# A two-layer decoder step on eight cores: the gate's silu by tanh, and the norms' inverse roots by a power on POOL

## The chip, the cores and the metric

The kernel runs on all eight cores of one Trainium2 chip. Every core executes the same program on its own share of the data: one of the eight prompts (2048 tokens) and 16 of the 128 samples (one new token each). There is no exchange between cores. The metric is the device time of the slowest core in microseconds (us); less is better.

A core's engines run side by side, each through its own queue in order: TensorE (PE; its weight loads are listed as PEld), VectorE (DVE), ScalarE (ACT), GpSimd (POOL) and SyncE (SP). POOL and SP also issue the DMA transfers. Engines wait for each other by semaphores.

## The reference

The reference is one inference step of a trunk of two layers. With `rms_norm(x, g) = x * rsqrt(mean(x^2) + 1e-5) * g`:

```python
# layer A: chunked spatial-gating MLP, d 1024, width 2048, chunks of 128 tokens
xn = rms_norm(h, norm_g)
u, v, gate = split(xn @ w_in, 3)
v = rms_norm(v, v_norm_g)
z = (lower triangle of w_s, per group of 256 columns) @ v + b_s     # mixes tokens of a chunk
h = h + (u * z * silu(gate)) @ w_out
# layer B: sliding-window attention, 16 query heads, 4 key/value heads of 64, window 128, sinks
k, v = split(rms_norm(h, kv_norm) @ w_kv, 2); k = rotary(k)
q, gate = split(rms_norm(h, norm_b) @ w_in_b, 2); q = rotary(q)
p = softmax([q k^T / 8 within the window, sink])[without the sink]
h = h + ((p @ v) * silu(gate)) @ w_out_b
y = rms_norm(h, final_norm)
```

Outputs are y for prompts and samples, the key/value windows they leave, and the samples' normalised v rows. For the samples, the window comes from a cache.

## The kernel before

**How the order comes about.** The program is written out in one order by hand, in Python loops. A small helper class, `FW`, records who wrote and read each tile and puts the semaphore waits in front of each instruction; each engine gets its instructions in the order in which the program text names them. So an instruction that waits holds up all that the text later gives to its engine.

**Layer A** (`layer_a_block`) goes through the prompt in four blocks of four chunks of 128 tokens; a fifth pass with one chunk does the samples. `front_stats` loads a chunk of x, squares and sums it on ACT (L338), takes the inverse root (`rstd_from_ss`, L340) and scales x (L341, ACT). `front_T` transposes it (PE L349, DVE L352). Then PE makes v (L375); ACT squares and copies it out (L378, L381); DVE sums (L386); `rstd_from_ss` follows (L388), and DVE scales the mixing matrix (L390). Sixteen column groups follow: PE makes gate, u and z (L411, L414, L417), ACT the Silu (L421), DVE two products (L423, L431), POOL the last product (L436). Before the output projection (L446, DVE adds at L449, POOL writes h to `h1s`) `next_front` starts the next block's first two chunks, with the transposes of the first. In the sample pass, the loads of four of layer B's weights are issued on POOL after v's norm, into buffers from which layer A's v weights were read. `barrier_all` stands ahead of the sample pass and behind it.

**Layer B** is a loop with the index i over 16 prompt tiles of 128 tokens and one sample tile, with three tiles in work at once. In one turn: `stage_b1` of tile i+1 (PE transposes L595, DVE L598 and L601); scores of tile i for key heads 0 and 1 (`attn_scores`: PE L695 to L699 into two PSUM banks, exponentials on ACT, L704); `og_transpose` of tile i-1 (PE L767, ACT L769); `stage_b2` of tile i+1 (PE: keys and values L610, queries L632, gate L645; ACT copies; rotary steps on DVE; a key copy on POOL, L628; the gate's Silu on ACT, L648); `layer_b_tail` of tile i-1 (PE L673, DVE residual adds L676, ACT sum of squares L680, `rstd_from_ss` L682, DVE L683, output DMA on POOL); `attn_pv` (L715) and the scores of heads 2 and 3; `stage_a` of tile i+2 (ACT sum of squares L587, `rstd_from_ss` L589, ACT scaled copy L590); `stage_b3` (PE transposes L655 and L663, ACT key copies L658 and L660, DVE L666); `attn_og` (DVE L752 to L759, POOL product L762, whose result the next turn's `og_transpose` reads). Three PSUM buffers `pp` for projections and transposes, and two banks `pS` for scores, are used in turn.

The sample tail (after the loop) has a Silu of its own (L843), attention against the cache, and `layer_b_tail` for the sample tile.

`rstd_from_ss` is one DVE step (x/width + eps, L254) and two on ACT: Ln (L256) and Exp with the scale -0.5 (L258). `mhalf` and `.half` don't exist before the change; the two tiles `egb` (128x512, float32) are allocated and not used.

Of the kernel before, what the change touches and what calls it, by code (L numbers as in the profile page):

```python
# [6 lines left out]
F32 = mybir.dt.float32  # L7
BF16 = mybir.dt.bfloat16
AF = mybir.ActivationFunctionType
ALU = mybir.AluOpType  # L10
# [8 lines left out]
EPS = 1e-5  # L19
# [183 lines left out]
def build_program():  # L203
# [43 lines left out]
    with contextlib.ExitStack() as es:  # L247
        fw = FW(nc, es)
        FWREF[0] = fw
        pe, act, dve, pool, sp = fw.pe, fw.act, fw.dve, fw.pool, fw.sp  # L250
        V, S, G, P_ = nc.vector, nc.scalar, nc.gpsimd, nc.tensor

        def rstd_from_ss(ss_ap, tmp_t, out_t, n, width):
            fw.op(dve, lambda: V.tensor_scalar(out=tmp_t[0:n, 0:1], in0=ss_ap, scalar1=1.0 / width, scalar2=EPS,  # L254
                                               op0=ALU.mult, op1=ALU.add), reads=[tmp_t.src], writes=[tmp_t])
            fw.op(act, lambda: S.activation(out=tmp_t[0:n, 0:1], in_=tmp_t[0:n, 0:1], func=AF.Ln),  # L256
                  reads=[tmp_t], writes=[tmp_t])
            fw.op(act, lambda: S.activation(out=out_t[0:n, 0:1], in_=tmp_t[0:n, 0:1], func=AF.Exp, scale=-0.5),  # L258
                  reads=[tmp_t], writes=[out_t])

        def body():
            identb = fw.sb("identb", [128, 128], BF16, dma=True)
# [12 lines left out]
            tmx = fw.sb("tmx", [128, 1], F32)  # L275
            rsx = fw.sb("rsx", [128, 1], F32)
            tmx.src = ssx
            ssv = fw.sb("ssv", [128, 4], F32)
            ssv1 = fw.sb("ssv1", [128, 1], F32)
            tmv = fw.sb("tmv", [128, 1], F32)  # L280
            rsv = fw.sb("rsv", [128, 1], F32)
            tmv.src = ssv1

            WSH = [fw.sb(f"WSH{i}", [128, 8, 512], BF16, dma=True) for i in range(4)]
            with contextlib.ExitStack() as ea:
# [21 lines left out]
                def next_pa():  # L307
# [10 lines left out]
                      reads=[xs[0]], writes=[btile])  # L318
# [159 lines left out]
            with contextlib.ExitStack() as eb:  # L478
# [126 lines left out]
                def stage_b2(ti, nt, par, sample):  # L605
                    sgt = sgt2[ti % 2]
# [35 lines left out]
                    if not sample:  # L642
                        for cb in range(2):
                            pq = next_pp()
                            fw.group([lambda k=k: P_.matmul(pq[0:nt, :], hbT[:, k, 0:nt], WQG[2 + cb][:, k, :],  # L645
                                                            start=(k == 0), stop=(k == 7)) for k in range(8)],
                                     reads=[hbT, WQG[2 + cb]], writes=[pq])
                            fw.op(act, lambda: S.activation(out=sgt[0:nt, cb * 512:(cb + 1) * 512], in_=pq[0:nt, :],  # L648
                                                            func=AF.Silu), reads=[pq], writes=[sgt])

                def stage_b3(ti, nt):
                    qT = qT2[ti % 2]
# [67 lines left out]
                def attn_finish(ti):  # L720
                    sgt = sgt2[ti % 2]
                    for b in range(3):
                        h0 = 7 * b
                        nh = min(7, 16 - h0)
                        fw.op(dve, lambda: V.tensor_tensor(out=den[:, h0:h0 + nh].unsqueeze(2), in0=po[b][:, 0:nh, 64:65],
                                                           in1=esink[:, h0:h0 + nh].unsqueeze(2), op=ALU.add),
                              reads=[po[b], esink], writes=[den])
                    fw.op(dve, lambda: V.reciprocal(out=rden[:], in_=den[:]), reads=[den], writes=[rden])
                    for b in range(3):
                        h0 = 7 * b  # L730
                        nh = min(7, 16 - h0)
                        fw.op(dve, lambda: V.tensor_tensor(out=on[:, h0:h0 + nh, :], in0=po[b][:, 0:nh, 0:64],
                                                           in1=rden[:, h0:h0 + nh].unsqueeze(2).broadcast_to([128, nh, 64]),
                                                           op=ALU.mult), reads=[po[b], rden], writes=[on])
                    fw.op(pool, lambda: G.tensor_tensor(out=og[:], in0=on[:].rearrange("p h d -> p (h d)"), in1=sgt[:],
                                                        op=ALU.mult), reads=[on, sgt], writes=[og])
                    pT = next_pT()
                    fw.group([lambda m=m: P_.transpose(pT[:, m, :], og[:, m * 128:(m + 1) * 128], identb[:]) for m in range(8)],
                             reads=[og, identb], writes=[pT])
                    fw.op(act, lambda: S.activation(out=ogT[:], in_=pT[:], func=AF.Copy), reads=[pT], writes=[ogT])  # L740

                def rows(ti):
                    if ti == NT:
# [21 lines left out]
                def og_transpose():  # L765
                    pT = next_pT()
                    fw.group([lambda m=m: P_.transpose(pT[:, m, :], og[:, m * 128:(m + 1) * 128], identb[:]) for m in range(8)],  # L767
                             reads=[og, identb], writes=[pT])
                    fw.op(act, lambda: S.activation(out=ogT[:], in_=pT[:], func=AF.Copy), reads=[pT], writes=[ogT])  # L769

                stage_a_load(0, 128, *rows(0))
                stage_a(0, 128)
# [224 lines left out]
```

How the kernel before makes its waits and increments, by code:

```python
    def _wait(self, issuer, comp, deps):  # L125
        for h, v in deps.items():
            if h is self.pe and comp is self.pe:
                continue
            if issuer.seen.get(h, 0) < v:
                issuer.h.wait_ge(h.sem, v)
                issuer.seen[h] = v
# [9 lines left out]
    def op(self, eng, fn, reads=(), writes=()):  # L141
        if self.muted:
            return None
        deps = self._deps(eng, reads, writes)
        self._wait(eng, eng, deps)
        ins = fn()
        ins.then_inc(eng.sem, 1)
        self._commit(eng, reads, writes, 1)
        return ins
# [24 lines left out]
    def barrier_all(self):  # L174
        if self.muted:
            return None
        holders = self.engs + self.dma_holders
        for e in self.engs:
            for h in holders:
                if h is e:
                    continue
                if h.cnt > 0 and e.seen.get(h, 0) < h.cnt:
                    e.h.wait_ge(h.sem, h.cnt)
                    e.seen[h] = h.cnt
# [18 lines left out]
def build_program():  # L203
# [723 lines left out]
                            in0=osb[rows].rearrange("p b (m r) -> p r m b", r=2)[:, r],  # L927
                            in1=sgT[rows], op=ALU.mult), reads=[osb, sgT], writes=[ogT])
                    layer_b_tail(NT, 128, hb, ysm[:, :], NS)
        try:
            body()
        except StopBuild:
            pass
        for h in fw.engs + fw.dma_holders:
            if h is not sp and h.cnt > 0 and sp.seen.get(h, 0) < h.cnt:
                sp.h.wait_ge(h.sem, h.cnt)
                sp.seen[h] = h.cnt
    return nc
```

## Time and profile before

| what | value |
|---|---|
| median of 3 runs | 1169.89 us (1167.43 to 1172.62) |
| the profiled execution, span of its slowest core | 1168.6 us |
| spans of the eight cores in it | 1157.6 to 1168.6 us |
| PE busy | 901.1 us (77%) |
| ACT busy | 489.4 us (42%) |
| DVE busy | 370.1 us (32%) |
| POOL busy | 204.8 us (18%) |

The span runs from the first to the last instruction of the slowest core (core 7), whose trace is the one read here. Of the time that lies around the span in that execution the profile has no record, so the span stands for it; the median of the runs is 1.3 us above it. A matmul's end is modelled, so a busy PE is not a PE at its peak. The granted clock is the share of TensorE's full clock (2.4 GHz) that it was given in a stretch; 0.50 is 1.2 GHz. Lines such as L256 are lines of the kernel.

### The profile page before, as it was taken

How to read it: one execution, taken by the hardware profiler on the slowest of the kernel's cores; microseconds unless marked ns; L12 is line 12 of the kernel's file. 1: busy time of each engine (PE TensorE's matmuls, PEld its weight loads, DVE VectorE, ACT ScalarE, POOL GpSimd, SP SyncE). 2: the span in 40 equal slices, each digit the busy share in tenths (PEclk: the TensorE clock that was granted, in tenths of full speed). 3: DMA queues.
4: the chain of work that ended last, by engine and by line, in shares of the span. 5: the costliest groups of instructions: out<-in, count | busy, mean ns of one | idle time of the engine just before them, and what ended most of it. 6: DMA issues, size and time to landing. Idle time of an engine off the chain costs nothing.

```text
span 1168.6 us, 16379 instructions; the slowest of 8 cores (1157.6 to 1168.6 us)
## 1 busy us (share of the span) xinstructions
PE 901.1 (77%) x5374; PEld 458.1 (39%) x5374; DVE 370.1 (32%) x863; ACT 489.4 (42%) x970; POOL 204.8 (18%) x229
## 2 busy tenths in 40 slices
PE   0699899989999899984836877777778777776433
PEld 0244444444444344432612444443444343433221
DVE  0123322332233223311412344333333334334223
ACT  2361318120821164101414656565555555555221
POOL 5003200320023001310332233111111111111100
PEclk9899899999999899987967888888887889888555
DMA  9999541003200220012979243111111111135000
GB/s 145 185 185 158 78 162 55 1 1 126 91 1 1 79 103 1 2 46 100 131 149 117 19 55 55 38 37 37 37 38 37 38 37 37 37 82 127 37 1 3
DMA packets 57859, 77.90 MB, mean 67 GB/s; under 512 B 22544, under 2 KB 46640, under 8 KB 57568
## 3 DMA queue, kind: packets, MB, share of 16 engines
q0 software_dynamic: 46288, 44.18, 21.8%
q1 hardware_dynamic: 11488, 32.69, 10.3%
q8 instruction: 44, 0.72, 0.2%
q14 instruction: 39, 0.32, 0.1%
HBM read 85.86 MB, written 21.95 MB: 92 GB/s over the span
## 4 chain that ended last, share of the span: by engine, by line
PE 68%; ACT 9%; DMA 7%; DVE 7%; issue 4%; POOL 4%; DVEq 0%; ACTq 0%; POOLq 0%; SPq 0%
PE ps_pa L446 11%; PE ps_pa L411 10%; PE ps_pa L375 10%; PE ps_pa L414 10%; PE ps_pp L673 6%; PE ps_pp L632 5%; PE ps_pp L645 4%; DMA sb_WSH<-w_in_a 4%; PE ps_pp L610 3%; POOL sb_og L762 3%; DMA sb_mcur<-mcur 3%; ACT L256 2%; ACT sb_PT L704 2%; ACT sb_ysB L680 2%; DVE sb_qT L666 2%
## 5 line engine op out<-in xcount | busy, mean ns | idle before, releaser
L375 PE MATMUL ps_pa<-sb_WSH,sb_xT 128*128 128x512 bf16 x544 | 128.9, 399 | 11.5 <-DMA sb_WSH<-w_in_a 10.0
L436 POOL TENSOR_TENSOR sb_yT<-sb_zzb,sb_usg 128x512 bf16<-128x512 bf16 (+1 forms) x80 | 80.5, 1007 | 319.7 <-DVE sb_zzb L431 300.1
L411 PE MATMUL ps_pa<-sb_xT,sb_WA 128*128 128x512 bf16 (+1 forms) x640 | 130.9, 347 | 1.0 <-issue 0.6
L414 PE MATMUL ps_pa<-sb_xT,sb_WA 128*128 128x512 bf16 (+1 forms) x640 | 130.7, 347 | 0.0
L446 PE MATMUL ps_pa<-sb_WO,sb_yT 128*128 128x512 bf16 x544 | 126.3, 397 | 4.7 <-POOL sb_yT L436 4.7
L421 ACT ACTIVATE sb_sgb<-ps_pa 128x512 bf16<-128x512 f32 (+1 forms) x80 | 42.6, 533 | 189.6 <-PE ps_pa L411 178.8
L423 DVE TENSOR_TENSOR sb_usg<-ps_pa,sb_sgb 128x512 bf16<-128x512 f32 (+1 forms) x80 | 48.9, 611 | 149.3 <-PE ps_pa L417 140.2
L704 ACT ACTIVATE sb_PT<-ps_pS 128x512 bf16<-128x512 f32 x124 | 71.6, 594 | 39.0 <-PE ps_pS L699 37.2
L375 PEld LDWEIGHTS ps_pa<-sb_WSH,sb_xT 128*128 128x128 bf16 x544 | 54.6, 102 | 79.9 <-issue 23.8
L446 PEld LDWEIGHTS ps_pa<-sb_WO,sb_yT 128*128 128x128 bf16 x544 | 55.1, 102 | 74.1 <-issue 15.5
L414 PEld LDWEIGHTS ps_pa<-sb_xT,sb_WA 128*128 128x128 bf16 x640 | 57.9, 98 | 60.4
L411 PEld LDWEIGHTS ps_pa<-sb_xT,sb_WA 128*128 128x128 bf16 x640 | 55.5, 98 | 47.7 <-issue 1.2
L338 ACT ACTIVATE sb_xsn<-sb_xs 128x1024 bf16<-128x1024 f32 x17 | 17.8, 1047 | 129.5 <-DMA sb_xs<-xp 60.5
L673 PE MATMUL ps_pp<-sb_WOB,sb_ogT 128*128 128x512 bf16 x272 | 67.1, 404 | 6.0 <-DVE sb_ogT L925 4.8
L695 PE MATMUL ps_pS<-sb_mprev,sb_identb 128*128 128x512 bf16 x60 | 27.7, 461 | 53.2 <-ACT sb_PT L704 53.2
L632 PE MATMUL ps_pp<-sb_WSH,sb_hbT 128*128 128x512 bf16 x272 | 62.0, 381 | 0.0
L349 PE MATMUL ps_pa<-sb_identb,sb_xsn 128*128 128x128 bf16 x136 | 13.2, 255 | 57.0 <-ACT sb_xsn L341 57.0
L449 DVE TENSOR_TENSOR sb_hsA<-ps_pa,sb_hsA 128x512 f32<-128x512 f32 x34 | 23.5, 692 | 105.0 <-PE ps_pa L446 105.0
L762 POOL TENSOR_TENSOR sb_og<-sb_on,sb_sgt 128x1024 bf16<-128x1024 bf16 x16 | 33.7, 2109 | 117.3 <-DVE sb_on L759 69.0
L378 ACT ACTIVATE sb_vraw<-ps_pa 128x512 bf16<-128x512 f32 x68 | 40.3, 593 | 25.6 <-PE ps_pa L375 22.1
L595 PE MATMUL ps_pp<-sb_identb,sb_hsn 128*128 128x128 bf16 x136 | 15.2, 280 | 43.3 <-ACT sb_hsn L590 23.9
L680 ACT ACTIVATE sb_ysB<-sb_hsB 128x1024 f32<-128x1024 f32 x17 | 18.0, 1057 | 72.9 <-DVE sb_hsB L676 72.9
(156 smaller groups left out, 1331.0 us busy)
## 6 DMA issues: line engine op xcount, KB each, us to landing
h1s<-sb_hsA POOLq DMA_DIRECT2D x17, 512.0 KB, 3.0
sb_hsB<-h1s SPq DMA_DIRECT2D x17, 512.0 KB, 4.3
sb_WA<-w_in_a POOLq DMA_DIRECT2D x8, 1024.0 KB, 73.3
sb_xs<-xp SPq DMA_DIRECT2D x16, 512.0 KB, 5.6
sb_hsA<-xp SPq DMA_DIRECT2D x16, 512.0 KB, 3.8
yp<-sb_ysB POOLq DMA_DIRECT2D x16, 512.0 KB, 4.8
sb_WSH<-w_in_a POOLq DMA_DIRECT2D x4, 1024.0 KB, 30.4
sb_WO<-w_out_a POOLq DMA_DIRECT2D x2, 2048.0 KB, 109.4
```

The source lines that it names most:

```text
L375: fw.group([lambda k=k: P_.matmul(pvb[0:nt, :], xTc[c][:, k, 0:nt], wt[:, k, :], start=(k == 0), stop=(k == 7)) for k in range(8)], reads= ...
L411: fw.group([lambda k=k: P_.matmul(pg[:, 0:N], wg[:, k, co:co + 128], xT[:, k, 0:N], start=(k == 0), stop=(k == 7)) for k in range(8)], rea ...
L414: fw.group([lambda k=k: P_.matmul(pu[:, 0:N], wu[:, k, co:co + 128], xT[:, k, 0:N], start=(k == 0), stop=(k == 7)) for k in range(8)], rea ...
L421: fw.op(act, lambda: S.activation(out=sg_[:, 0:N], in_=pg[:, 0:N], func=AF.Silu), reads=[pg], writes=[sg_])
L423: fw.op(dve, lambda: V.tensor_tensor(out=us_[:, 0:N], in0=pu[:, 0:N], in1=sg_[:, 0:N], op=ALU.mult), reads=[pu, sg_], writes=[us_])
L436: fw.op(pool, lambda: G.tensor_tensor(out=yT[:, cc, 0:N], in0=zz_[:, 0:N], in1=us_[:, 0:N], op=ALU.mult), reads=[zz_, us_], writes=[yT])
L446: fw.group([lambda cc=cc: P_.matmul(pob[0:nt, :], yT[:, cc, c * 128:c * 128 + nt], WO[db][:, cc, :], start=(cc == 0), stop=(cc == 15)) for ...
L632: fw.group([lambda k=k: P_.matmul(pq[0:nt, :], hbT[:, k, 0:nt], WQG[cb][:, k, :], start=(k == 0), stop=(k == 7)) for k in range(8)], reads ...
L645: fw.group([lambda k=k: P_.matmul(pq[0:nt, :], hbT[:, k, 0:nt], WQG[2 + cb][:, k, :], start=(k == 0), stop=(k == 7)) for k in range(8)], r ...
L673: fw.group([lambda m=m: P_.matmul(pob[0:nt, :], ogT[:, m, 0:nt], WOB[db][:, m, :], start=(m == 0), stop=(m == 7)) for m in range(8)], read ...
L704: fw.op(act, lambda: S.activation(out=ptb[:], in_=psb[:], func=AF.Exp, scale=0.125), reads=[psb], writes=[ptb])
L762: fw.op(pool, lambda: G.tensor_tensor(out=og[:], in0=on[:].rearrange("p h d -> p (h d)"), in1=sgt[:], op=ALU.mult), reads=[on, sgt], write ...
```

## The change

The norms' inverse root no longer goes through Ln and Exp on ACT: both steps, the scale with eps and a power with the exponent -0.5 (as a tensor, `mhalf`), are given to POOL. This holds for all four callers of `rstd_from_ss`. In layer B, the prompt tiles' gate uses silu(x) = 0.5 * x * (1 + tanh(x/2)): ACT takes tanh(x/2) into `egb`, DVE forms (tanh + 1) * x, and the factor 0.5 is put on the copy that follows the transposes of the gated output. Layer A's Silu (L421) and the sample tail's (L843) stay as they are.

```diff
         def rstd_from_ss(ss_ap, tmp_t, out_t, n, width):
-            fw.op(dve, lambda: V.tensor_scalar(out=tmp_t[0:n, 0:1], in0=ss_ap, scalar1=1.0 / width, scalar2=EPS,
-                                               op0=ALU.mult, op1=ALU.add), reads=[tmp_t.src], writes=[tmp_t])
-            fw.op(act, lambda: S.activation(out=tmp_t[0:n, 0:1], in_=tmp_t[0:n, 0:1], func=AF.Ln),
-                  reads=[tmp_t], writes=[tmp_t])
-            fw.op(act, lambda: S.activation(out=out_t[0:n, 0:1], in_=tmp_t[0:n, 0:1], func=AF.Exp, scale=-0.5),
-                  reads=[tmp_t], writes=[out_t])
+            fw.op(pool, lambda: G.tensor_scalar(out=tmp_t[0:n, 0:1], in0=ss_ap, scalar1=1.0 / width, scalar2=EPS,
+                                                op0=ALU.mult, op1=ALU.add), reads=[tmp_t.src], writes=[tmp_t])
+            fw.op(pool, lambda: G.tensor_tensor(out=out_t[0:n, 0:1], in0=tmp_t[0:n, 0:1], in1=tmp_t.half[0:n, 0:1],
+                                                op=ALU.pow), reads=[tmp_t, tmp_t.half], writes=[out_t])
...
+            mhalf = fw.sb("mhalf", [128, 1], F32)
+            fw.op(pool, lambda: G.memset(mhalf[:], -0.5), writes=[mhalf])
+            tmx.half = mhalf
...
+            tmv.half = mhalf
...
-                            fw.op(act, lambda: S.activation(out=sgt[0:nt, cb * 512:(cb + 1) * 512], in_=pq[0:nt, :],
-                                                            func=AF.Silu), reads=[pq], writes=[sgt])
+                            eg_ = egb[cb]
+                            fw.op(act, lambda: S.activation(out=eg_[0:nt, :], in_=pq[0:nt, :], func=AF.Tanh, scale=0.5),
+                                  reads=[pq], writes=[eg_])
+                            fw.op(dve, lambda: V.scalar_tensor_tensor(out=sgt[0:nt, cb * 512:(cb + 1) * 512], in0=eg_[0:nt, :],
+                                                                      scalar=1.0, in1=pq[0:nt, :], op0=ALU.add,
+                                                                      op1=ALU.mult), reads=[pq, eg_], writes=[sgt])
...
-                    fw.op(act, lambda: S.activation(out=ogT[:], in_=pT[:], func=AF.Copy), reads=[pT], writes=[ogT])
+                    fw.op(act, lambda: S.activation(out=ogT[:], in_=pT[:], func=AF.Copy, scale=0.5), reads=[pT], writes=[ogT])
```

## Rows read from the trace of the kernel before

**Rows 1.** The chain that ended last, shares of the span by engine

```profile
PE 68%; ACT 9%; DMA 7%; DVE 7%; issue 4%; POOL 4%; DVEq 0%; ACTq 0%; POOLq 0%; SPq 0%
```

**Rows 2.** Groups by line: line, engine, operation, count | busy us, mean ns | idle before, releaser

```profile
L256 ACT ACT_TABLE_LOAD x19 | 24.4, 1283 | 10.4 <-DVE sb_tmx L254 5.7 <-DVE sb_tmv L254 4.7
L648 ACT ACT_TABLE_LOAD x16 | 20.5, 1283 | 9.3 <-PE ps_pp L645 9.3
```

**Rows 3.** Timeline, one tile: start us, us, engine, line, operation, out<-in, count [idle before]

```profile
760.38 0.19 ACT L680 ACTIVATION_READ_ACCUMULATOR sb_ysB<-sb_hsB 128x1 f32 x1
760.66 0.15 DVE L254 TENSOR_SCALAR sb_tmv<-sb_ssv 128x1 f32<-128x1 f32 x1 [1.40 <-ACT sb_ysB L680]
760.90 1.28 ACT L256 ACT_TABLE_LOAD   x1 [0.34 <-DVE sb_tmv L254]
762.19 0.20 ACT L256 ACTIVATE sb_tmv<-sb_tmv 128x1 f32<-128x1 f32 x1
762.60 1.07 ACT L704 ACTIVATE sb_PT<-ps_pS 128x512 bf16<-128x512 f32 x2
762.79 1.28 DVE L683 SCALAR_TENSOR_TENSOR sb_ysB<-sb_hsB,sb_rsv,sb_gfrow 128x1024 f32<-128x1024 f32 x1 [1.97 <-ACT sb_rsv L258]
763.32 0.38 PE L695 MATMUL ps_pS<-sb_mprev,sb_identb 128*128 128x512 bf16 x1 [3.56 <-ACT sb_PT L704]
764.68 0.61 POOL L169 DMA_DIRECT2D yp<-sb_ysB  x1 [13.83 <-DVE sb_ysB L683]
```

**Rows 4.** Windows: stretch, length, busy us of five engines, granted clock, DMA share, GB/s

```profile
656.40:1065.10 408.70, 308.95 (x1963) 165.83 (x1961) 161.30 (x463) 239.96 (x449) 71.91 (x75) 0.86 0.22 47
713.50:742.00 28.50, 21.12 (x145) 11.36 (x143) 11.74 (x34) 17.68 (x34) 9.15 (x11) 0.94 0.42 57
918.40:949.10 30.70, 23.69 (x140) 12.51 (x140) 11.43 (x34) 16.90 (x32) 4.30 (x4) 0.78 0.12 35
787.00:788.00 1.00, 0.99 (x14) 0.70 (x12) 0.49 (x1) 0.36 (x1) 0.00 (x0) 1.00 0.00 0
792.00:793.00 1.00, 1.00 (x4) 0.46 (x3) 0.30 (x1) 0.23 (x2) 0.14 (x1) 0.50 0.00 0
```

**Rows 5.** Timeline, ACT in the first attention tile

```profile
646.45 1.28 ACT L704 ACT_TABLE_LOAD   x1
```

**Rows 6.** Groups by line and shape, two of POOL's

```profile
L762 POOL TENSOR_TENSOR sb_og<-sb_on,sb_sgt 128x1024 bf16<-128x1024 bf16 x16 | 33.7, 2109 | 117.3 <-DVE sb_on L759 69.0 <-PE ps_pS L699 27.3 <-ACT sb_PT L704 21.0
L436 POOL TENSOR_TENSOR sb_yT<-sb_zzb,sb_usg 128x128 bf16<-128x128 bf16 x16 | 6.8, 426 | 12.0 <-DVE sb_zzb L426 7.3 <-DVE sb_usg L423 4.5
```

**Rows 7.** Timeline, change from layer A's first block to its second

```profile
135.51 1.15 POOL L436 TENSOR_TENSOR sb_yT<-sb_zzb,sb_usg 128x512 bf16<-128x512 bf16 x1 [2.52 <-DVE sb_tmx L254]
137.33 1.15 ACT L341 ACTIVATE sb_xsn<-sb_xs,sb_rsx 128x1024 bf16<-128x1024 f32 x1
```

**Rows 8.** Timeline, `stage_a` in the tile of rows 3

```profile
765.94 0.19 ACT L587 ACTIVATION_READ_ACCUMULATOR sb_hsn<-sb_hsB 128x1 f32 x1
767.07 1.15 ACT L590 ACTIVATE sb_hsn<-sb_hsB,sb_rsx 128x1024 bf16<-128x1024 f32 x1
```

**Rows 9.** Waits of PE, 656 to 1070 us: total us, times, longest

```profile
PE ps_pp L767 <- POOL sb_og L762: 21.6, 15, 2.4
```

**Rows 10.** Timeline, the gate in the next tile

```profile
781.58 1.28 ACT L648 ACT_TABLE_LOAD   x1 [0.67 <-PE ps_pp L645]
785.07 0.69 DVE L676 TENSOR_TENSOR sb_hsB<-ps_pp,sb_hsB 128x512 f32<-128x512 f32 x1 [2.96 <-PE ps_pp L673]
```

**Rows 11.** Timeline, sample pass of layer A

```profile
557.91 0.90 POOL L169 DMA_DIRECT2D sb_WSH<-w_kv  x1 [15.16 <-PE ps_pa L375]
564.59 0.16 DVE L386 TENSOR_REDUCE sb_ssv<-sb_ssv 128x1 f32<-128x4 f32 x1 [11.10 <-ACT sb_vraw L378]
```

**Rows 12.** The chain that ended last in order of time, around the layer change

```profile
592.75 3.40 DMA h1s<-sb_hsA
600.09 32.32 DMA sb_mcur<-mcur
```

**Rows 13.** First line of the page

```profile
span 1168.6 us, 16379 instructions; the slowest of 8 cores (1157.6 to 1168.6 us)
```

More of the change, by code:

```diff
@@ L768, in og_transpose @@
                              reads=[og, identb], writes=[pT])
-                    fw.op(act, lambda: S.activation(out=ogT[:], in_=pT[:], func=AF.Copy), reads=[pT], writes=[ogT])
+                    fw.op(act, lambda: S.activation(out=ogT[:], in_=pT[:], func=AF.Copy, scale=0.5), reads=[pT], writes=[ogT])
                 stage_a_load(0, 128, *rows(0))
```

## Prediction

> **What bounds the kernel now.** Read first the chain of work that ended last: TensorE (PE) holds 68% of it, ScalarE (ACT) 9%, so PE sets the end, and what another engine does counts only where PE waits for it [rows 1]. Then read ACT's costliest groups: 35 of its instructions at L256 and L648 are table loads of 1283 ns, because the gate's Silu and the norms' Ln and Exp take turns [rows 2]. Whether a load costs time is seen only in the order of one tile of layer B. There ACT ends the final norm's sum of squares at 760.57 (760.38 + 0.19), waits for DVE's scale step, loads a table at 760.90, runs Ln and Exp, and starts the exponentials of the third head group only at 762.60. PE can't write the fourth group's scores before those have read the banks: it starts at 763.32, after 3.56 us of idling [rows 3]. So a final norm that only the output needs stands in ACT's queue ahead of work for which PE waits.
>
> **The norms' roots leave ACT (the main term).** Each `rstd_from_ss` loses one DVE and two ACT steps and gains two POOL steps. In the tile, 2.03 us pass from the end of the sum (760.57) to the exponentials (762.60). Afterwards ACT goes straight on; for the step from one instruction to the next I take 0.10 us, as the handoffs here. Gain 1.93 us: 1.28 for the load, 0.65 for the wait with Ln and Exp [rows 3]. Layer B has 14 tiles of this form between 656.40 and 1065.10 [rows 4]: 14 x 1.93 = 27.0. The first attention tile has no final norm yet, but a load at 646.45 before its exponentials, and one for its Silu: with PE's own gate matmuls as the floor I take 1.6 of the 2.56 [rows 5]. The last attention tile has no load (no Silu before it): 0.65. In the sample tail the Silu follows the last prompt norm on ACT directly: 0.65. Sum 29.9.
>
> By the row a load costs 1.28 us, and Ln follows it without a pause (762.18 to 762.19) [rows 3]. The Trainium skill, "ScalarE: Activation LUTs", section "What ACT_TABLE_LOAD costs", adds a drain of about 1.38 us, 2.66 in all. By that the 14 tiles would give 19 us more, some 1116 us. The stretch of 2.03 us is measured whole and holds no such drain, so the row decides.
>
> **What the POOL pair costs.** No row shows a power, nor a one-element operation of two inputs on POOL. Its products take 0.43 us for 128 elements and 1.15 for 512 [rows 6, 7]: 1.9 ns an element over a start of about 0.18. For the power I bound 0.1 us (under a product's start) to 2.1 (the dearest product, L762) [rows 6] and take 0.3: the tile has one element per partition, so the 128-element row is the nearest. With 0.15 for the scale step and three handoffs of 0.13 (0.09 between ACT and DVE [rows 3], a little more for POOL), the pair's latency is L = 0.85 us, or 0.55 + the power.
>
> Who waits for it? (1) *Layer A's three block changes:* the pair stands behind POOL's last product, which ends at 136.66; the copy that PE waits for started at 137.33 [rows 7]. The copy comes up to 0.2 us later: +0.5 in all (bounds -0.3 and, at 2.1 us, +5.7). (2) *The final norm:* DVE's L683 (1.28) waits, and behind it POOL's own output DMA (0.61) [rows 3]; PE doesn't. (3) *The next tile's norm* (`stage_a`): from the end of its sum (766.13) to its scaled copy (767.07) the old path took 0.94 [rows 8], so 0.85 is no loss. Behind the copy are the transposes, the key copies and two groups of scores, all ahead of the gated output's transposes in PE's queue; there PE waits for POOL's product 21.6/15 = 1.44 us a tile [rows 9]. So the copy may come 1.44 later at no cost. But POOL must also be free: counted from the end of the final norm's sum it holds L, waits for L683, issues its DMA and is free at L + 2.1; the next sum ends at 3.6; the copy is due at 3.6 + 0.94 + 1.44 = 6.0. So 2L + 2.1 <= 6.0: **L up to about 2.0 us costs nothing, and each us beyond costs two in a tile.**
>
> **The gate.** Tanh takes Silu's place on ACT at the same size; two DVE steps of 512 elements are added per tile, about 0.69 each, as the residual add of that size. The Silu load was hidden: loaded at 781.58, both Silus are done at 784.2, and ACT then waits for the residual add, which starts with PE's data at 785.07 [rows 10]. Without the load the second tanh ends about 783.8 (PE's gate matmuls are the floor) and the second DVE step about 784.7, 0.35 before the add is due. So 0; if that cover were gone, 0.4 x 15 = 6. The halving rides on a copy's scale: 0.
>
> **The layer change.** In the sample block the pairs now stand on POOL ahead of four weight DMAs. The first went out at 557.91, when PE let go of its buffer; now it waits for the sum of v, reduced at 564.59, or 1.3 earlier as the block's first norm saves a load [rows 11]. So the first issue moves by some 6 us and the transfers with it, and the write of h that ends the barrier (592.75 to 596.15) stands behind them in POOL's queue [rows 12]. That takes back the 1.3 us gained in the block: 0 (bounds -1.4 and +3). Behind the barrier the first norm waits for POOL's memsets; this and the first tile are covered by the mask's load, 32 us until 632.4 [rows 12]. At the kernel's start weights are awaited anyway.
>
> **The clock.** After 3.8 us of idle PE the granted clock, 1.00 at 787 us, was 0.50 (1.2 GHz) at 792; tiles range from 28.5 us at 0.94 to 30.7 at 0.78, 29.2 on average (408.7/14) [rows 4]. The idling shrinks from 3.56 to about 1.6 us. If all tiles ran as the one at 0.94: 14 x 0.7 = 9.7; a second pause per tile, before the next transposes, stays. I take half, 5 (bounds 0 and 9.7).
>
> **Sum:** 29.9 - 0.5 + 5 = 34.4 off the span of 1168.6 [rows 13] gives 1134.2. The span is 1.3 under the median of the runs (1169.89), which spread by 2.7 about it; so 1135.
>
> **The rivals.** (a) *Slower: the power is dear.* Place: two pairs per tile on POOL. Price: 2 x (L - 2.0) in 15 tiles, L - 0.9 at three block changes. Loss meets gain at 34 = 30 (L - 2.0) + 3 (L - 0.9), L = 2.9, a power of 2.4 us; at 3 us it is 1134 + 54, about 1189. Against: POOL's 1024-element product takes only 2.1. For: no row shows that a power costs like a product. Between 1.4 and 2.4 us it eats a part: at 2.1, 1160.
> The Trainium skill, "GPSIMD Engine Reference", section "Engine selection", speaks against elementwise steps on POOL: about twice VectorE's time with two inputs. Here that is +0.15 on L and nothing on the sum.
> (b) *The loads stay.* If no table holds both Tanh and Exp, a tile loads one before tanh (hidden, as now) and one before the exponentials. Then a tile gains 0.65 only: 14 x 0.65 + 0.65 + 0.65 - 0.5 = 9.9, with 1 for the clock 1158 (span) or 1159. For: Silu needed its own. Against: the load before Ln at 760.90 serves the Exps at 762.60 too, so tables are chosen for what follows [rows 3]. No row shows Tanh. The Trainium skill, "ScalarE: Activation LUTs", section "Table sets: the hidden batching unit", lists tanh beside exp in one set, which speaks against this rival.
>
> **How the numbers follow.** Forecast (power up to 1.4 us, clock term within its bounds): 0.76, 1126 to 1147. Power of 1.4 to 2.4 us: 0.08, 1135 to 1168. Loads stay: 0.07, 1159. Power dearer, slower: 0.06, above 1175. Something else that leaves it unchanged: 0.03. The range 1123 to 1153 holds the first case, with the spread of the runs, and about half of the second. Half a percent (6 us) is about what a measurement can tell from no change: faster 0.90, same 0.04, slower 0.06.
>
> **What would show it.** Right: no table loads at L256 or in layer B's tiles; exponentials 0.1 us after the final norm's sum; tiles near 26.9 us; about 1.6 us of PE idling before the fourth scores; a power of 0.2 to 0.5 us. Wrong: a power above 1.4 us, with PE's transposes waiting for the scaled copy; loads at L704; the residual add late behind the gate's second step; a later end of the barrier.

## The result, and the profile after

The changed kernel takes **1114.15 us** (median of 4 runs, 1113.34 to 1114.92), the kernel before, beside it, 1171.26 (1167.43 to 1173.92): a ratio of **0.9506, interval 0.948 to 0.9532**. That is 57 us less where the prediction said 35 (1135, range 1123 to 1153): the sign was right, the size too small by 22 us. In several of the runs below, pairs of cores ran at a lower clock than the rest; a figure called "of the undisturbed cores" is the span of the others (1152 to 1174 us in the kernel before), and a tile's length is always read on such a core.

The first three views of the changed kernel answer to [rows 13], [rows 1] and [rows 2]: the page's first line, the chain by engine, and the groups by line (busy us, mean ns, then the engine's idle time ahead of them).

```profile
span 1113.3 us, 16406 instructions; the slowest of 8 cores (1099.1 to 1113.3 us)
...
PE 70%; DMA 7%; DVE 7%; issue 5%; POOL 5%; ACT 5%; DVEq 0%; ACTq 0%; POOLq 0%; SPq 0%
...
L256 POOL TENSOR_TENSOR sb_rsx<-sb_tmx,sb_mhalf 128x1 f32<-128x1 f32 x34 | 18.9, 555 | 5.3 <-POOL sb_tmx L254 0.4
L254 POOL TENSOR_SCALAR sb_tmx<-sb_ssx 128x1 f32<-128x1 f32 x34 | 6.3, 186 | 41.8 <-ACT sb_xsn L340 25.1 <-ACT sb_hsn L589 15.0
L319 ACT ACT_TABLE_LOAD x1 | 1.3, 1283 | 9.8 <-DMA sb_xs<-bs 9.8
L497 ACT ACT_TABLE_LOAD x1 | 1.3, 1283 | 22.5 <-POOL sb_kTz L536 22.5
L849 ACT ACT_TABLE_LOAD x1 | 1.3, 1283 | 0.0
L878 ACT ACT_TABLE_LOAD x1 | 1.3, 1283 | 3.2 <-PE ps_pS L873 3.2
```

ACT's share of the chain fell from 9% to 5%. The last four rows are all table loads that are left, none in layer B's tiles. A power of one element per partition takes 0.55 us on POOL, three times the scale step.

Next the timeline of one tile of the changed kernel, as in [rows 3] (start, us, engine, line; in brackets the idle time before).

```profile
825.88 0.19 ACT L686 ACTIVATION_READ_ACCUMULATOR sb_ysB<-sb_hsB 128x1 f32 x1
825.97 1.07 ACT L710 ACTIVATE sb_PT<-ps_pS 128x512 bf16<-128x512 f32 x2
826.70 0.38 PE L701 MATMUL ps_pS<-sb_mprev,sb_identb 128*128 128x512 bf16 x1 [1.43 <-ACT sb_PT L710]
829.14 0.62 POOL L169 DMA_DIRECT2D yp<-sb_ysB  x1 [2.03 <-DVE sb_ysB L689]
829.84 0.18 POOL L254 TENSOR_SCALAR sb_tmx<-sb_ssx 128x1 f32<-128x1 f32 x1
830.17 0.56 POOL L256 TENSOR_TENSOR sb_rsx<-sb_tmx,sb_mhalf 128x1 f32<-128x1 f32 x1
830.88 1.15 ACT L592 ACTIVATE sb_hsn<-sb_hsB,sb_rsx 128x1024 bf16<-128x1024 f32 x1 [1.32 <-POOL sb_rsx L256]
832.28 0.61 PE L597 MATMUL ps_pp<-sb_identb,sb_hsn 128*128 128x128 bf16 x8 [2.52 <-DVE sb_rden L761]
```

The exponentials start 0.10 us ahead of the sum's end, where they came 2.03 behind it; PE's pause before the fourth scores is 1.43 us instead of 3.56. A second pause, which the kernel before has too, has grown: ahead of the next tile's transposes (L597) PE idles 2.52 us here, against 1.65 in a tile of before (the next row). The row names DVE, but the transposes start 0.25 us behind the scaled copy's end (830.88 + 1.15 = 832.03), and that copy waited 1.32 us for the power.

```profile
739.10 0.61 PE L595 MATMUL ps_pp<-sb_identb,sb_hsn 128*128 128x128 bf16 x8 [1.65 <-DVE sb_den L752]
```

Where the gain lies, on all cores: layer B's 16 gated products (POOL's L768, the attention's output times the gate; L762 before) cut the span in three. On the mean of eight cores the first of them starts at 648.7 us (before 651.5), the 15 tiles to the last take 25.43 us each (before 28.86), and 78.2 us follow it (before 79.2). So **51.4 us lie in the tiles**, 2.8 ahead of them and 1.0 behind, 55 on the mean of the cores. The part ahead of the tiles scatters: it is 646.2 to 648.0 us in e12, e13, e14 and e16 below, whose layer A is that of the changed kernel. The windows of one good tile in either kernel show what a tile lost besides ACT's wait (stretch, length, PE's busy us, granted clock, DMA); first before, then after, each cut at the third group's exponentials:

```profile
713.50:732.63 19.13, 14.78 (x91) 1.00 0.43 28
732.63:737.56 4.93, 3.69 (x34) 0.65 0.48 124
737.56:742.00 4.44, 2.65 (x20) 1.00 0.27 106
```

```profile
808.94:825.97 17.03, 15.50 (x93) 0.99 0.00 1
825.97:829.86 3.89, 2.40 (x34) 1.00 0.05 12
829.86:834.11 4.25, 1.82 (x14) 0.90 0.75 240
```

The same 34 matmul records behind the pause took 4.93 us at a granted clock of 0.65 and now take 3.89 at 1.00. This is the tile that [rows 4] shows at 0.94 over all, and that I had taken for an undisturbed one.

### The profile page after: what moved, and what is told of

Read it like the earlier page. It is cut to its first block, busy times and chain, and to the rows that moved or that the text cites. A ratio compares the mean times of both kernels' runs of the same rounds, so it can differ in the third digit from the quotient of the medians.

```text
span 1113.3 us, 16406 instructions; the slowest of 8 cores (1099.1 to 1113.3 us)
## 1 busy us (share of the span) xinstructions
PE 879.2 (79%) x5374; PEld 444.6 (40%) x5374; DVE 382.0 (34%) x827; ACT 408.3 (37%) x793; POOL 256.3 (23%) x366
## 4 chain that ended last, share of the span: by engine, by line
PE 70%; DMA 7%; DVE 7%; issue 5%; POOL 5%; ACT 5%; DVEq 0%; ACTq 0%; POOLq 0%; SPq 0%
PE ps_pa L448 12%; PE ps_pa L413 11%; PE ps_pa L416 10%; PE ps_pa L377 10%; PE ps_pp L679 6%; PE ps_pp L634 5%; PE ps_pp L647 5%; DMA sb_WSH<-w_in_a 4%; DMA sb_mcur<-mcur 3%; POOL sb_og L768 3%; PE ps_pp L612 3%; DVE sb_on L765 2%; PE ps_pS L701 2%; ACT sb_PT L710 2%; DVE sb_qT L672 2%
## 5 line engine op out<-in xcount | busy, mean ns | idle before, releaser
L377 PE MATMUL ps_pa<-sb_WSH,sb_xT 128*128 128x512 bf16 x544 | 125.7, 392 | 9.6 <-DMA sb_WSH<-w_in_a 8.1
L448 PE MATMUL ps_pa<-sb_WO,sb_yT 128*128 128x512 bf16 x544 | 129.4, 403 | 4.7 <-POOL sb_yT L438 4.7
L254 POOL TENSOR_SCALAR sb_tmv<-sb_ssv 128x1 f32<-128x1 f32 x34 | 6.4, 190 | 327.3 <-ACT sb_ysB L686 211.2
L597 PE MATMUL ps_pp<-sb_identb,sb_hsn 128*128 128x128 bf16 x136 | 14.4, 270 | 54.1 <-ACT sb_hsn L592 30.3
L768 POOL TENSOR_TENSOR sb_og<-sb_on,sb_sgt 128x1024 bf16<-128x1024 bf16 x16 | 33.9, 2118 | 59.5 <-DVE sb_on L765 56.2
L433 DVE SCALAR_TENSOR_TENSOR sb_zzb<-ps_pa,sb_gvT,sb_btile 128x512 bf16<-128x512 f32 x64 | 47.5, 742 | 0.0
```

The lines of the kernel that those rows point to most:

```text
L377: fw.group([lambda k=k: P_.matmul(pvb[0:nt, :], xTc[c][:, k, 0:nt], wt[:, k, :], start=(k == 0), stop=(k == 7)) for k in range(8)], reads= ...
L433: fw.op(dve, lambda: V.scalar_tensor_tensor(out=zz_[:, 0:N].rearrange("p (c i) -> p c i", c=nch), in0=pz[:, 0:N].rearrange("p (c i) -> p c ...
L448: fw.group([lambda cc=cc: P_.matmul(pob[0:nt, :], yT[:, cc, c * 128:c * 128 + nt], WO[db][:, cc, :], start=(cc == 0), stop=(cc == 15)) for ...
```

## The experiments

Each of these rows is the window from the first to the last gated product on one core, 15 tiles (stretch, length, busy us of PE, PEld, DVE, ACT and POOL, granted clock, DMA share, GB/s).

The kernel before:

```profile
656.40:1088.60 432.20, 323.44 (x2070) 174.03 (x2068) 172.15 (x494) 249.73 (x470) 75.23 (x78) 0.86 0.22 49
```

The changed kernel:

```profile
654.80:1035.60 380.80, 307.06 (x2074) 163.09 (x2072) 187.10 (x493) 201.40 (x385) 97.33 (x136) 0.90 0.26 56
```

e3, the kernel before with PE kept busy in its pause:

```profile
657.90:1072.20 414.30, 336.25 (x2220) 172.44 (x2217) 171.67 (x494) 248.21 (x470) 75.23 (x77) 0.94 0.22 51
```

e4, the changed kernel with two Squares too many:

```profile
651.60:1083.70 432.10, 325.58 (x2074) 175.54 (x2072) 186.55 (x493) 233.81 (x415) 97.28 (x136) 0.85 0.21 49
```

e14, with one:

```profile
650.50:1056.20 405.70, 320.70 (x2074) 168.55 (x2072) 187.03 (x493) 218.38 (x400) 97.32 (x136) 0.87 0.23 52
```

e7, with PE kept busy in the second pause:

```profile
643.50:1023.20 379.70, 317.91 (x2196) 168.75 (x2194) 187.89 (x493) 198.31 (x385) 97.39 (x136) 0.97 0.24 56
```

e8b, with the final norm's Square late:

```profile
643.10:999.50 356.40, 302.96 (x2072) 157.85 (x2070) 183.56 (x493) 200.41 (x385) 104.57 (x135) 0.93 0.26 58
```

e10, the best version:

```profile
655.90:1000.20 344.30, 280.73 (x2053) 148.91 (x2051) 220.05 (x491) 195.50 (x379) 108.95 (x134) 0.99 0.26 60
```

Lengths divided by 15 (those without a row here are read in the same way), with how much later than in the changed kernel the third group's exponentials come (read in each kernel's own timeline):

| kernel | delay, us | tile, us | clock | time, us |
|---|---|---|---|---|
| before | 2.13 | 28.8 | 0.86 | 1171 |
| e2, gate alone | 2.13 | 28.8 | 0.87 | 1170.5 |
| e3, before, PE kept busy | 2.13 | 27.6 | 0.94 | 1150.8 |
| e4, after with delay | 2.30 | 28.8 | 0.85 | 1166 |
| e14, after with half of it | 1.15 | 27.0 | 0.87 | 1141 |
| e1b, norms alone | 1.41 | 27.1 | 0.88 | 1125 to 1140 |
| after | 0 | 25.4 | 0.90 | 1114 |
| e8b, Square late | -1.0 | 23.8 | 0.93 | 1078 to 1092 |

A row's length less PE's busy time is PE's idle time. From before to after, PE's busy time for the same work fell by **16.4 us** (323.44 to 307.06) and its idle time by **35.0** (108.8 to 73.7). Where PE idled, 656 us to 1070 before and to 1020 after (total us, times, longest; the wait for the gated product before, 21.6, is in [rows 9]):

```profile
PE ps_pS L695 <- ACT sb_PT L704: 52.1, 23, 3.8
PE ps_pp L595 <- DVE sb_qT L666: 10.8, 8, 1.4
PE ps_pp L595 <- DVE sb_den L752: 8.7, 5, 1.9
...
PE ps_pp L595 <- ACT sb_hsn L590: 1.7, 1, 1.7
```

```profile
PE ps_pS L701 <- ACT sb_PT L710: 21.1, 19, 1.4
PE ps_pp L597 <- DVE sb_rden L761: 12.6, 5, 2.5
PE ps_pp L597 <- DVE sb_den L758: 11.1, 6, 2.0
...
PE ps_pp L597 <- ACT sb_hsn L592: 7.2, 3, 2.7
PE ps_pp L773 <- POOL sb_og L768: 5.7, 14, 0.7
```

The wait for the exponentials fell by 31.0 us and that for the gated product by 15.9; the pause ahead of the transposes grew by 9.7 (21.2 to 30.9).

### Is it the clock? PE kept busy in its pause, with ACT's wait untouched (e3)

```
attn_pv(i, 1, p1)
+wm = next_pp()
+fw.group([lambda: P_.matmul(wm[:, :], identb[:], mcur[:], start=True, stop=True)
+          for _ in range(10)], reads=[identb, mcur], writes=[wm])
```

> The kernel before with ten matmuls of 128x512 without use (2.1 us at the full clock) in PE's pause of 3.56 us ahead of the fourth group's scores; ACT, DVE, POOL and every wait for ACT are untouched. Clock theory: PE's matmuls behind the pause run at 0.38 and 0.27 us instead of 0.63 and 0.42, a tile is 0.9 to 1.3 us shorter, 1171 - 14 to 19 = 1152 to 1157. Rival (the clock is worth little and the missing gain came from elsewhere): within 3 us of the kernel before, or slower by what the matmuls stand in the way.

Ratio to before 0.9821, interval 0.9789 to 0.9853: **21 us less, with every table load and all of ACT's waits in place**. The timeline of e3:

```profile
785.64 2.32 PE L806 MATMUL ps_pp<-sb_mcur,sb_identb 128*128 128x512 bf16 x10
789.63 0.38 PE L695 MATMUL ps_pS<-sb_mprev,sb_identb 128*128 128x512 bf16 x1 [1.67 <-ACT sb_PT L704]
```

PE still waits until ACT's exponentials are out (2.32 us of matmuls, then 1.67 of idling), but goes on at 0.38 us a mask product (the matmul of L695, which writes the mask into the bank). In the kernel before the second mask product behind the pause reads:

```profile
733.96 0.63 PE L695 MATMUL ps_pS<-sb_mcur,sb_identb 128*128 128x512 bf16 x1
```

The clock theory stands, with its number: 1.2 us a tile. PE's busy time says the same: of the 336.25 us in e3's row the added matmuls hold 34.8, and the rest, 301, is 22 less than before. So the gain is in the speed of PE's own matmuls, and not in a wait that the added ones moved.

### Is it ACT's delay that brings this on? (e4, e14)

```
+for _ in range(2 if ti < NT else 0):          # e14: 1
+    fw.op(act, lambda: S.activation(out=yb[0:nt, :], in_=hb[0:nt, :], func=AF.Square), reads=[hb], writes=[yb])
 fw.op(act, lambda: S.activation(out=yb[0:nt, :], in_=hb[0:nt, :], func=AF.Square, accum_out=...
```

> The changed kernel with two more Squares of 128x1024 without use on ACT, ahead of the final norm's own, so that the third group's exponentials come some 1.95 us later in each of 15 tiles: the delay that the change took away, put back with no table load and no step on DVE. Clock theory: it costs what the change gave, 15 x 3.3 = 49, so 1163. Sizes as forecast (only the delay itself and about 5 us of clock): 15 x 1.95 + 5 = 34, so 1148. If the third group's exponentials were not what sets the tile: 1114 to 1125.

> The changed kernel with one Square without use ahead of the final norm's, 0.97 us of delay in place of 1.95. If the price is proportional (3.4 us for 1.95): 1.7 us a tile, 27.1, so 1139. If the clock gives way only late: 0.97 a tile, 26.4, so 1129.

e4 takes 1165.94 us (1164.75 to 1178.67; ratio to before 0.9984, interval 0.9926 to 1.0042): two idle Squares give back nearly all that the change gained, with no table load and no DVE step; tiles are 28.8 us again. Its two extra Squares delay ACT 2.30 us, not 1.95. e14 takes 1140.67 us (1139.44 to 1151.89; ratio 0.9748, interval 0.9665 to 0.983). The price is **about proportional, 1.4 us of tile for each us of ACT's delay** (3.3 / 2.30, 1.6 / 1.15; 3.4 / 2.13 = 1.6 from before, and 1.7 / 1.41 = 1.2 from e1b, whose other work differs). Its parts are not: by the rows above PE's busy time grows by 13.6 us in e14 and 18.5 in e4, its idle time by 11.3 and 32.8. So that the clock gives way only late is refuted: most of its price is there at half the delay.

### Each half of the change alone (e1, e2)

e1 has the new `rstd_from_ss` and the old gate; e2 the new gate and the old `rstd_from_ss`.

> The norms' roots by the power on POOL, the gate still by Silu. Table loads: if Silu and the exponentials need different tables, as the kernel before suggests, a tile loads one for the gate and one in front of the third head group's exponentials, about 34 loads in all; the exponentials then start 1.3 to 1.4 us after the final norm's sum, against 2.03 before and 0 in the changed kernel. Sizes as forecast (a tile gains what ACT's path loses, 0.65, and little else): 14 x 0.65 + 1.3 and about 1 for the clock, 1171 - 11 = 1160. Clock theory (of the 3.4 us that a tile gained, 1.3 are PE's matmuls behind the pause, which ran at the low clock before): the pause is still about 2.9 us, so the clock still falls and this gain stays away too: 1155 to 1160. Rival (the missing 1.3 us a tile come from something else that the norms' move frees on DVE and ACT): 1171 - 11 - 19 = 1141.

> The norms' roots by the power on POOL with the Silu gate, measured again: in the first measurement the cores were disturbed, but its trace shows 32 loads in layer B, the exponentials 1.30 us after the final norm's sum and a pause of 2.86 us before the fourth scores. A delay of 1.3 us is left of 2.03. If a tile loses time in proportion to ACT's delay, with the 57 us over 2.03 us, 1114 + 57 x 1.3 / 2.0 = 1151. If the clock gives way only with the last of the pause (it falls at 3.56 us of idling, and not at 1.43), the delay costs its own length and no more: 1114 + 15 x 1.3 + 3 = 1136 to 1140.

> The gate by Tanh and the two DVE steps, the norms still by Ln and Exp on ACT. If one table holds Tanh, Ln and Exp, layer B has no loads, the exponentials start about 0.75 us after the final norm's sum, and 1.28 us a tile leave the path: 14 x 1.28 and the clock's share, 1138 to 1153. If no table holds all three (Tanh and Exp share one, Ln and Exp share one, as the two kernels show), there are two loads a tile as before and the time stays within 5 us of the kernel before: 1166 to 1176. In the second case the gain of the change belongs to neither half alone.

e2: ratio 0.9993, interval 0.9972 to 1.0015, nothing. e1 and e1b: undisturbed cores 1125 to 1140 us, 31 to 32 us less on average. In e1b's timeline and groups the load that is left stands on the path:

```profile
778.42 0.19 ACT L682 ACTIVATION_READ_ACCUMULATOR sb_ysB<-sb_hsB 128x1 f32 x1
778.62 1.28 ACT L706 ACT_TABLE_LOAD   x1
779.92 1.09 ACT L706 ACTIVATE sb_PT<-ps_pS 128x512 bf16<-128x512 f32 x2
```

So neither half takes the load away: Silu needs another table than the exponentials, and so, with Tanh in its place, does Ln (e2 still loads 36 times at L256 and at its tanh). The gain of 57 is not a sum of halves (0 and some 31). That the norms alone gain 31 is more than my estimates for "loads stay" (1159 ahead of the result, 1155 to 1160 and then 1151 here); the rivals' figures, 1141 and 1136 to 1140, were nearer. The clock theory's reason for no gain, that the clock still falls at a pause of 2.86 us, fails in size: over e1b's tiles (28.8 - 27.1 = 1.7 each, 26 us) PE's busy time is 314.4 us, 9 less than before, and its idle time 92.0, 17 less. What else the norms' move frees was not tried by itself.

### How much slower may the pair on POOL be? (e5, e12, e13, e15)

The power is issued twice: everywhere (e5), in layer B's norm of the next tile (e12), in the final norm (e13), in layer A and the sample block (e15).

```
+            if getattr(tmp_t, 'twice', False):
+                fw.op(pool, lambda: G.tensor_tensor(out=out_t[0:n, 0:1], in0=tmp_t[0:n, 0:1], ..., op=ALU.pow), ...)
             fw.op(pool, lambda: G.tensor_tensor(out=out_t[0:n, 0:1], in0=tmp_t[0:n, 0:1], ..., op=ALU.pow), ...)
```

> The changed kernel with the power made twice in every norm, so that each pair on POOL takes 0.55 us more, some 1.8 in place of 1.25. By the forecast (up to 2.0 us cost a tile nothing; three block changes of 0.55): 1114 + 2, 1114 to 1118. Rival (the tolerance was counted too wide: in the trace after, PE's transposes start 0.2 us behind the scaled copy, and the wait for POOL's product that stands behind them has shrunk to 0.41 us a tile): 0.14 to 0.55 a tile, 1118 to 1124.

> The changed kernel with the power made twice in layer B's norm of the next tile alone. Forecast's tolerance (1.44 us of wait for the gated product covers it): tiles stay at 25.4 us, 1114. Rival (PE waits for the scaled copy at once, and the clock falls further in the longer pause): tiles of 26.9 us as with all powers doubled, 15 x 1.5 = 23, so 1137.

> The changed kernel with the power made twice in layer B's final norm alone. Forecast (DVE's product and POOL's output DMA wait for it, PE doesn't): tiles of 25.4 us, 1114. Rival (the later DMA holds POOL when the next tile's pair is due, and the tile pays twice): 26.0 us or more, above 1120.

> The changed kernel with the power made twice in layer A and the sample block alone. Forecast (only three block changes wait for a pair, 0.55 each): 1116. By the sum of the run with all powers doubled (39 less the tiles' 23): 1128 to 1130, with PE's waits for the normed rows and for the scaled transposes grown in layer A.

e5: undisturbed cores 1141 to 1152 us, 39 more than after and far beyond forecast and rival, tiles of 26.9. Alone, the next tile's norm costs 0.6 us a tile (26.0; 1122 to 1126 us), the final norm 0.6 as well (26.0; 1124), layer A and the sample block 13 to 15 us (1127.5 and 1129.3 in all, tiles unchanged at 25.4). So the forecast, no cost in a tile, was wrong three times. Of the rivals, that of e12 was too dear (0.6 a tile, not 1.5), and those of e13 (26.0 us, above 1120) and e15 (1128 to 1130) came true. Up to the first gated product e5 and e15 lose the same, 16 us (663.8 against 647.7 on e5's undisturbed cores, 665.2 against 648.7 on the mean of all in e15); the rest is in the tiles, 1.6 us each where both norms are doubled, 5 us in all more than the two alone add up to. That excess was not followed up.

The final norm's 0.6 is the unexpected one, since PE doesn't wait for it. The timeline above has the reason: POOL's output DMA ends at 829.76 and the next tile's pair starts at 829.84, though its sum was there at 829.56. The queue is full; whatever the first pair adds, the second inherits. e13's own timeline agrees: its second power takes 0.69 us of the queue (825.41 to 826.10, with the step between), and the scaled copy waits 2.01 us for its pair in place of 1.32. In layer A, PE's waits come more often in e15, seven times against four and four against one (60 to 600 us: total, times, longest; first e15, core 2, then after, core 3; e15's core 3 has 33.7 and 5.6 in the same two rows):

```profile
PE ps_pa L354 <- ACT sb_xsn L346: 33.9, 7, 14.6
PE ps_pa L380 <- DVE sb_xT L357: 5.6, 4, 1.5
```

```profile
PE ps_pa L351 <- ACT sb_xsn L343: 29.3, 4, 13.4
...
PE ps_pa L377 <- DVE sb_xT L354: 1.5, 1, 1.5
```

### Taking POOL's DMA out of the way (e16)

```
-fw.dma(pool, rows_out, yb[0:n_out, :], yb, reads=[yb])
+fw.dma(sp, rows_out, yb[0:n_out, :], yb, reads=[yb])
```

> The changed kernel with the output's DMA issued by SP in place of POOL. If the next tile's pair waits for that issue on POOL: the pair starts up to 0.25 us earlier (its sum ends at 829.56 in the trace, it starts at 829.84), the scaled copy with it, 15 x 0.25 to 0.3, so 1109 to 1111. If the pair starts when its sum is there anyway: 1114.

1110.0 and 1111.1 us, as expected in time. But tiles went only from 25.4 to 25.3, under 2 us in all; most of the rest, 2.5 us on the mean of the cores, lies ahead of the first gated product (646.2 against 648.7), where no output is written, so it is scatter and part of the hit is luck. In e16's timeline the pair does start earlier, and the scaled copy waits 1.19 us in place of 1.32. That the issue on POOL delays the pair is supported, and it is small.

### PE kept busy in the second pause (e7)

The block of e3 with eight matmuls, behind `stage_b3` of the changed kernel.

> The changed kernel with eight matmuls of 128x512 without use (1.7 us at the full clock) in PE's other pause, 2.5 us while it awaits the scaled copy. Clock theory: tiles alternate now between 25.2 us at 0.97 and 26.2 at 0.83; if the second pause does this, all come to 25.2: 14 x 0.5 = 7, so 1107, 1103 to 1110. Rival (the low stretches have another cause, or the matmuls stand in the way): 1113 to 1120.

The clock over the tiles rose from 0.90 to 0.97 and a tile took 25.3 us all the same; the undisturbed cores are at 1096 to 1113, no gain, the rival's figure. The added matmuls hold 33.7 of the 317.91 us in e7's row; PE's own work takes the other 284, 23 less than the 307.06 of the changed kernel, and the tile is no shorter for it: behind the added matmuls PE still waits 20.6 us over the 15 tiles for ACT ahead of the transposes (L597). A higher clock is worth something only where PE's matmuls set the end; here the chain through the power and the scaled copy does.

### What is left on the path (e8 to e11)

e8 puts the final norm's Square behind the next tile's, and its product and DMA behind the next tile's transposes. e9 moves the next tile's norm ahead of the residual add. e10 does both, with the next tile's transposes ahead of the division and the gated product's transposes behind the q matmuls. e11 is e9 with the power twice.

```
 e8   stage_a(nx + 1): Square, pair;  + final norm's Square, pair;  scaled copy
 e9   + stage_a(nx + 1, 128)   ahead of layer_b_tail(i - 1, ...)
 e10  + stage_b1(nx + 1, 128)  ahead of attn_og(i);  og_transpose() inside stage_b2, ahead of the gate
```

> The changed kernel with the final norm's Square behind the next tile's Square, in ACT's wait for the power, and the norm's product and output DMA behind the next tile's transposes. Theory (what stands on ACT ahead of the third group's exponentials sets the tile): they start some 0.95 us earlier and PE's pause before the fourth scores shrinks from 1.43 to about 0.5; 14 x 0.95 = 13, so 1101, 1096 to 1106. Rival (the tile is by now set by the chain through the power, the scaled copy and the gated product): 1110 to 1116.

> The final norm's Square behind the next tile's Square, measured again, since most cores were disturbed in the first measurement. There the undisturbed cores came to 1074 to 1091 us, and core 3's tiles to (1002.9 - 645.7) / 15 = 23.8 us, against 25.4 in the changed kernel. Both say about 24 us less than the changed kernel: 1090, 1085 to 1095. If the first reading was a chance of the clock: 1101, the 13 us of the shorter pause alone.

> The changed kernel with the next tile's norm (Square, power, scaled copy) moved ahead of the residual add in program order, into ACT's idle time behind the gate, so that the power's latency is no longer waited for. Theory (the tile's second half waits for the power and the scaled copy, as the doubled power suggests): PE's pause of 2.5 us ahead of the transposes falls to about 1.2, the copy of q on DVE, and a tile gains 1.3 us and its share of the clock: 15 x 1.3 to 1.8, so 1087 to 1095. Rival (the chain over DVE's reciprocal, the gated product on POOL and its transposes is as long: PE waited 0.41 us there): PE merely waits at the gated product instead, 15 x 0.4, so 1106 to 1110.

> The kernel with the next tile's norm early, and the power made twice in every norm. The doubled power cost the changed kernel some 39 us, 1.5 a tile and the rest in layer A. If a tile paid because PE awaited the scaled copy, the copy now has slack: the tile's length is that of the run with the norm early alone, and only layer A's 14 us remain. If a tile paid for another reason (the clock, POOL's product behind the pairs), it is 1.5 us a tile longer again.

> All that the runs point to in one kernel: the final norm's Square late, the next tile's norm early, the next tile's transposes with their two scalings ahead of the attention's division on DVE, and the gated product's transposes behind the q matmuls. PE should then hardly wait for ACT or POOL in a tile; PE is busy for some 20 us of it. With 21.5 to 22.5 us a tile: 1114 - 15 x 2.9 to 3.9 = 1056 to 1071. If a wait comes up elsewhere (the weights' groups of matmuls finding their banks unread): 1085.

> The kernel with the final norm's Square late, the next tile's norm and transposes early and the gated product's transposes behind the q matmuls, again. The undisturbed cores gave 1071 to 1085 us, tiles of 23.0 us: 1085 is expected, 1080 to 1088.

**e8** has tiles of 23.8 us, undisturbed cores at 1074 to 1092, better than its forecast (1096 to 1106) and its rival: taking the Square of 1.0 us from ahead of the exponentials was worth 1.6 a tile. By the rows above 20.3 us of it are idle time (73.7 to 53.4) and 4.1 busy time. The new order also takes the output's DMA from ahead of the next pair; by e8b's timeline that is little, the scaled copy starts 1.21 us behind its sum in place of 1.32. **e9** is slower than the change: 1112 to 1128 us, 26.1 a tile, beyond its forecast and its rival. The rival was right that PE waits for the gated product instead, 2.6 us a tile (the row below), and wrong on the price. It isn't the clock: PE's busy time in e9's tiles is 297.6 us at 0.95, 9 less than in the changed kernel, and its idle time 93.8, 20 more.

```profile
PE ps_pp L773 <- POOL sb_og L768: 36.2, 14, 2.6
```

**e11**, on top of that, has tiles of 26.4 (396.5 / 15): the doubled powers cost 0.4 a tile (26.0 in e9 on the same core) where they cost 1.5, so most of that price was indeed the wait for the scaled copy; the undisturbed cores are at 1136 to 1149. **e10** clears both pauses: tiles of 23.0 us at a clock of 0.99, undisturbed cores at 1071 to 1085 in both measurements, so about 1085 for the slowest, the expectation's second case and not the 1056 to 1071 of the first. It beats both kernels on those cores; a time of all eight it is not.

## Why the prediction was right or wrong

**Right: the place and the first-order mechanism.** ACT's queue ahead of the third group's exponentials set the tile; the change took the load, the wait and the two small steps from it. Forecast 1.93 us, measured 2.13 (2.03 [rows 3] plus the 0.10 by which the exponentials now lead). PE's pause was forecast at 1.6 us, measured 1.43. e4 shows it the other way round: with the delay put back, the time is back.

**Wrong: the clock's term, 5 us with an upper end of 9.7.** The tiles gained 51.4 us, 16.4 in PE's busy time, which is the clock's, and 35.0 in its idle time. The failed step is "if all tiles ran as the one at 0.94", halved: it gave 5 us where 16.4 were measured (and 22 in e3, with ACT untouched). That tile was the best of the lot and not a healthy one: its 4.93 us behind the pause ran at 0.65. [rows 4] even held the row 792:793 at 0.50 right behind a pause; I used it to say that the clock falls, and not to price each matmul behind the pause (0.63 against 0.38 us in the trace of before). With the trace after, the 34 records take 4.93 us at 0.65 against 3.89 at 1.00: 1.0 us a tile, or 15 us in place of 5, which would have come to 1125.

**Too small: what PE waits less.** The forecast had 27.7 us for these tiles (27.0 and the last tile's 0.65), against 35.0 of idle time. The exponentials gave 31.0 in place of 27, and the wait for the gated product fell by 15.9, which the forecast counted as a reserve and not as a gain; 9.7 went back into the pause ahead of the transposes. That their sum stays within 7 us of the forecast is in part luck.

**Right with a miss of size: the power.** Taken at 0.3 us, measured 0.55, inside the bounds 0.1 to 2.1. From the sum's end to the scaled copy pass 1.32 us (829.56 to 830.88), not the 0.85 taken. At the block change the copy comes 1.12 us behind POOL's last product in place of 0.67 [rows 7]:

```profile
130.82 1.15 POOL L438 TENSOR_TENSOR sb_yT<-sb_zzb,sb_usg 128x512 bf16<-128x512 bf16 x1 [2.52 <-DVE sb_zzb L433]
...
133.09 1.15 ACT L343 ACTIVATE sb_xsn<-sb_xs,sb_rsx 128x1024 bf16<-128x1024 f32 x1 [3.74 <-POOL sb_rsx L256]
```

**Wrong: "L up to about 2.0 us costs nothing".** At the 1.3 us that it takes, the pause ahead of the transposes has already grown by 0.7 us a tile, and 0.69 us more cost 0.6 (e12, e13). Two parts of the sum failed. The slack of 1.44 us was PE's wait for the gated product in the rhythm of before [rows 9]; after, PE waits 5.7 us in 14 tiles for it, 0.4 each. In the two tiles whose windows stand above, that wait falls from 2.08 to 0.18 us. Of this 1.1 us is that the transposes start later against POOL's product (2.90 us ahead of it before, 739.10 to 742.00; 1.83 after, 832.28 to 834.11), and 0.8 that the matmuls between the two waits take 3.9 us in place of 3.1, at the lower clock of the last window (0.90). And I left out the step from DVE's product to POOL's DMA, 0.6 us in [rows 3] too (764.07 to 764.68): the pair and what follows hold POOL for 3.7 us (826.07 to 829.76), not 3.3, which is 2.1 behind a pair of 1.2. Rival (a) thus named the right place, and its point of decision was wrong: e5 loses 39 of the 57 us, 23 of them in the tiles, at a pair of some 1.9 us (1.2 + 0.69), where it saw no loss. Its price, two us a tile for each us of both pairs, is about what e5 shows (1.6 for 0.69).

**Right: no loads left.** Rival (b) fell: one table serves Tanh and the exponentials. The Trainium skill, "ScalarE: Activation LUTs", section "Table sets: the hidden batching unit", had them in one set; the four loads that are left agree. Its section "What ACT_TABLE_LOAD costs" puts a drain of about 1.38 us on each switch; e1b's rows show none, the exponentials start 0.02 us behind the load's 1.28. By its 2.66 us a tile the forecast would have been nearer, some 1116, for a reason that the rows refute. Had (b) come true it would not have been 1159 but nearer to e1b's 1125 to 1140, as the clock was left out there too.

**Right: the gate costs nothing.** Its second DVE step ends at 822.00 and the residual add is due at 822.35, the 0.35 us forecast. **Layer change and ends:** 2.8 us gained ahead of the tiles against 1.1 forecast (1.6 and -0.5), within the scatter of that part, and 1.0 behind against 0.65; what the moved weight DMAs cost by themselves was not tried.

```profile
821.31 0.69 DVE L653 SCALAR_TENSOR_TENSOR sb_sgt<-sb_egb,ps_pp 128x512 bf16<-128x512 f32 x1 [1.04 <-ACT sb_egb L651]
822.35 0.69 DVE L682 TENSOR_TENSOR sb_hsB<-ps_pp,sb_hsB 128x512 f32<-128x512 f32 x1 [0.35 <-PE ps_pp L679]
```

## What to carry to other kernels

A pause of PE can be paid twice, once for its length and again in the matmuls behind it (e3; not in e7, where another chain set the tile): price the stretch behind the pause at both clock levels from its own rows, and don't take the best tile for a healthy one. PE's busy time and idle time over the same work, before and after, tell the two payments apart. A slack read from a wait in the trace of before belongs to that rhythm; test it by lengthening the step (here doubling the power) ahead of relying on it. Work that only the output needs should stand behind what PE waits for in every queue, DMA issues included.

## What the runs showed of the hardware

A power of one element per partition takes POOL 0.55 us; the products' rows had suggested 0.2 to 0.4. Ten matmuls without use in a pause gained 21 us (e3), while eight in another raised the clock by 0.07 and gained nothing (e7).

In e10, DVE's small rotary steps run beside POOL's products, which they don't in the changed kernel (DVE and POOL of one tile of e10):

```profile
814.92 2.97 POOL L780 TENSOR_TENSOR sb_og<-sb_on,sb_sgt 128x1024 bf16<-128x1024 bf16 x1 [3.47 <-DVE sb_on L777]
815.83 2.12 DVE L568 TENSOR_TENSOR sb_ta<-sb_xf,sb_rope 128x32 f32<-128x32 f32 x1
```

The step of 128x32 took 2.12 us in place of 0.19, ending as POOL's product does, and that product 2.97 in place of 2.12. POOL's product itself began while DVE's norm product (L701, 814.63 to 815.91) ran, and from the end of that it took 2.0 us, near its usual 2.1: as if each engine waited for the other's instruction to end. The Trainium skill, "GPSIMD Engine Reference", section "Specifications", says that the two engines share their way to SBUF and get in each other's way when DVE reads two inputs from there; these rows agree, but the cause was not tested by itself.
